# Split fp32r products for the experts' gate and up weights, a new POOL order, and the residual through DRAM

### What does this kernel compute?

```python
D_MODEL, SEQ, N_EXPERTS, D_EXPERT, MOE_BLOCK = 1024, 2048, 32, 512, 128   # 4 groups of 8 experts, two of one group per token
...
def hierarchical_moe(h, w_group, b_group, w_router, b_router, w_gate, w_up, w_down):
    B, S, D = h.shape
    T = B * S
...   # top-1 group, then top-2 experts in it: expert_ids, weights per token
    M = T * TOP_K_IN_GROUP
    flat_e = expert_ids.reshape(M)
    flat_w = weights.reshape(M)
    flat_tok = jnp.arange(M) // TOP_K_IN_GROUP
...   # pairs sorted by expert, each expert padded to whole blocks of 128
    def expert_block(args):
        xb, e = args
        a = xb @ w_gate[e]
        u = xb @ w_up[e]
        return (jax.nn.silu(a) * u) @ w_down[e]
    out = lax.map(expert_block, (buf.reshape(n_blocks, MOE_BLOCK, D), block_e))
    y_sorted = out.reshape(P, D)[dest] * w_sorted[:, None].astype(h.dtype)
    y = jax.ops.segment_sum(y_sorted, tok_sorted, num_segments=T)
    return y.reshape(B, S, D)
...
        mixed = jnp.concatenate([diff_out.reshape(B, S, DIFF_WIDTH),
                                 fox_out.reshape(B, S, FOX_WIDTH)], axis=-1) @ w_out[l]
        x = x + gt_a * rms_norm(mixed, g_post_attn[l])

        h = rms_norm(x, g_pre_ffn[l]) * (1.0 + sc_f) + sh_f
        y = hierarchical_moe(h, w_group[l], b_group[l], w_router[l], b_router[l],
                             w_gate[l], w_up[l], w_down[l])
        x = x + gt_f * rms_norm(y, g_post_ffn[l])
```

### What was edited?

Gate and up weights are loaded raw (one buffer each), and DVE splits each into an fp32r high part and an fp32r rest, in two chunks; there is one buffer for each part. PE multiplies high by high, high by rest and rest by high, accumulating in one bank. x is split likewise: ACT copies the transposed bank as high part, PE subtracts that part from the bank by a product with minus the identity, and ACT copies the rest. Down stays plain fp32, read from one raw buffer that is loaded when the last block of the expert before has left it, in two halves with a semaphore each. DVE no longer multiplies gate and up or copies hidden and y: POOL multiplies (ACT has copied up out of PSUM), ACT copies. POOL's order in a step is multiply(g), fetch(g+2), send(g-1). x1 is kept in DRAM: `merge` stores it by block, `combine` loads it again. One table of counts tells PE which loads and splits a block waits for.

```diff
-W_GATE, W_UP, W_DOWN, EXPERT_WORDS = 0, KT * F, 2 * KT * F, 2 * KT * F + FT * D
+PIECES = ("w_gate", "w_up", "w_down")
+SPLIT = PIECES[:2]
+PIECE = KT * F
+CHUNKS = 2
+CHUNK = PIECE // CHUNKS
...
-def load_expert(eng, a, t, e, slot, free=lambda name: None):
-
-    for name, at, rows, cols in (("w_gate", W_GATE, KT, F), ("w_up", W_UP, KT, F), ("w_down", W_DOWN, FT, D)):
-        free(name)
-        eng.dma_start(t.weights[:, slot, at:at + rows * cols].rearrange("p (k n) -> p k n", n=cols),
-                      a[name][0, bass.ds(e, 1)].rearrange("a (p k) n -> p (a k) n", p=P)).then_inc(t.s_w[name][slot], 16)
+def load_piece(eng, a, t, e, name):
+
+    rows = D if name != "w_down" else F
+    eng.dma_start(t.raw[name][:, :].rearrange("p (k n) -> p k n", k=rows // P),
+                  a[name][0, bass.ds(e, 1)].rearrange("a (p k) n -> p (a k) n", p=P)).then_inc(t.s_raw[name], 16)
...
+                def store(i, b):
+                    sp.wait_ge(s["x1_steps"], 2 * i + 2)
+                    sp.dma_start(t.x1[bass.ds(i * P, P), :], x1_[b][:, :]).then_inc(s_x1[b], 16)
                     sp.wait_ge(s["h2_steps"], 2 * i + 2)
                     sp.dma_start(t.h2[bass.ds(i * P, P), :], h2[:, :]).then_inc(s["h2_stored"], 16)
...
+                    if not isinstance(i, int) or i >= 2:
+
+                        dve.wait_ge(s_x1[b], (i - b) * 8)
+                        dve.wait_ge(s["x1_squares"], i - 1)
...
-                with sp.Fori(1, EXPERTS // 2) as pair:
-                    for b in range(2):
-                        e = pair * 2 + b
-
-                        prev = sp.value_load(t.cum_prev[0:1, bass.ds(e, 1)], min_val=0, max_val=MAX_BLOCKS)
-                        load_expert(sp, a, t, e, b, lambda name: sp.wait_ge(s[reader[name]], prev))
+                def reload(e, name):
+                    sp.wait_ge(s_split[name], e * CHUNKS)
+                    load_piece(sp, a, t, e, name)
+
+                def reload_down(e):
+                    ended = sp.value_load(t.cum_blocks[0:1, bass.ds(e, 1)], min_val=1, max_val=MAX_BLOCKS)
+                    sp.wait_ge(s["down_product"], ended)
+                    load_piece(sp, a, t, e, "w_down")
+
+                reload(1, "w_gate")
+                reload(1, "w_up")
+                with sp.Fori(1, EXPERTS - 1) as e:
+                    reload_down(e)
+                    reload(e + 1, "w_gate")
+                    reload(e + 1, "w_up")
+                reload_down(EXPERTS - 1)
...
-                fetch(0)
-                fetch(1)
-                total = total_blocks(pool)
-                with pool.Fori(0, total) as g:
-                    fetch(g + 2)
+                def multiply(g):
+                    pool.wait_ge(s["gate_activated"], g + 1)
+                    pool.wait_ge(s["up_copied"], g + 1)
+                    pool.wait_ge(s["hidden_turned"], g)
+                    pool.tensor_tensor(hid[:, :], gate[:, :], up_sb[:, :], ALU.mult).then_inc(s["hidden"], 1)
+
+                def send(g):
 
                     pool.wait_ge(s["y_stored"], 16 * g)
                     pool.tensor_copy(rows[:, :], t.rows[:, bass.ds(g, 1)]).then_inc(s["rows_ready"], 1)
                     pool.wait_ge(s["rows_ready"], g + 1)
-                    pool.wait_ge(s["y_copied_a"], g + 1)
-                    pool.wait_ge(s["y_copied_v"], g + 1)
+                    pool.wait_ge(s["y_copied"], 2 * g + 2)
                     pool.sem_inc(s["hold"], 1)
                     pool.indirect_dma_start(out=t.y, out_offset=bass.IndirectOffsetOnAxis(ap=rows[:, 0:1], axis=0),
                                             in_=y[:, :], in_offset=None).then_inc(s["y_stored"], 16)
+
+                fetch(0)
+                fetch(1)
+                multiply(0)
+                fetch(2)
+                total = total_blocks(pool)
+                with pool.Fori(1, total) as g:
+                    multiply(g)
+                    fetch(g + 2)
+                    send(g - 1)
+                send(last_block(pool))
...
-                            mm = pe.transpose(xtp[h][:, j * P:(j + 1) * P], xg[:, h * TPB + j::KT], t.ident)
+                            mm = pe.matmul(xtp[h][:, j * P:(j + 1) * P], xg[:, h * TPB + j::KT], t.ident, start=(j == 0), stop=(j == TPB - 1),
+                                           is_transpose=True)
                         mm.then_inc(s["x_turned"], 1)
...
+                def x_rest(g):
+                    for h in range(2):
+                        pe.wait_ge(s["x_hi"], 2 * g + h + 1)
+                        pe.matmul(xtp[h][:, :], minus[:, :], xT_hi[:, h * TPB:(h + 1) * TPB, :].rearrange("p b n -> p (b n)"),
+                                  start=False, stop=True, skip_group_check=True).then_inc(s["x_rest"], 1)
...
+                def products(bank, name, xs, cols, lo, n, ready):
+
+                    steps = PIECE // cols
+                    hi, lo_ = w_hi[name], w_lo[name]
+                    for k in range(steps):
+                        if ready is not None and k % (steps // CHUNKS) == 0:
+                            pe.wait_ge(s_split[name], ready[k // (steps // CHUNKS)])
+                        at = slice(k * cols + lo, k * cols + lo + n)
+                        pe.matmul(bank[:, :], xs[0][:, k, :], hi[:, at], start=(k == 0), stop=False)
+                        pe.matmul(bank[:, :], xs[0][:, k, :], lo_[:, at], start=False, stop=False)
+                        mm = pe.matmul(bank[:, :], xs[1][:, k, :], hi[:, at], start=False, stop=(k == steps - 1))
+                    return mm
+
+                def gate_product(g, ready):
+                    pe.wait_ge(s["x_lo"], 2 * g + 2)
                     pe.wait_ge(s["gate_activated"], g)
-                    for k in range(KT):
-                        mm = pe.matmul(gp[:, :], xT[:, k, :], weight(slot, W_GATE, F, k, 0, F), start=(k == 0), stop=(k == KT - 1))
-                    mm.then_inc(s["gate_product"], 1)
-
-                def up_product(g, slot, loads):
-                    loaded("w_up", loads)
-                    pe.wait_ge(s["hidden"], g)
-                    for k in range(KT):
-                        mm = pe.matmul(up[:, :], xT[:, k, :], weight(slot, W_UP, F, k, 0, F), start=(k == 0), stop=(k == KT - 1))
-                    mm.then_inc(s["up_product"], 1)
+                    products(gp, "w_gate", (xT_hi, xT_lo), F, 0, F, ready).then_inc(s["gate_product"], 1)
+
+                def up_product(g, ready):
+                    pe.wait_ge(s["up_copied"], g)
+                    products(up, "w_up", (xT_hi, xT_lo), F, 0, F, ready).then_inc(s["up_product"], 1)
...
+                def down_product(g, half, loads):
+                    if half == 0:
+                        pe.wait_ge(t.s_raw["w_down"], loads)
+                        pe.wait_ge(s["hidden_copied"], g + 1)
+                    pe.wait_ge(s["y_copied"], 2 * g + half - (1 if half else 0))
+                    for k in range(FT):
+                        at = slice(k * D + half * BANK, k * D + half * BANK + BANK)
+                        mm = pe.matmul(yp[half][:, :], hidT[:, k, :], t.raw["w_down"][:, at], start=(k == 0), stop=(k == FT - 1))
+                    if half:
+                        mm.then_inc(s["down_product"], 1)
+                    else:
+                        mm.then_inc(s["down_half"], 1)
...
                 with pe.Fori(1, total) as g:
-                    slot = slot_of(g)
-                    last = slot_of(g - 1)
-                    loads = loads_for(g)
-                    last_loads = loads_for(g - 1)
-                    gate_product(g, slot, loads)
+                    ready = ready_for(g)
+                    loads = down_ready(g - 1)
                     turn_hidden(g - 1)
-                    up_product(g, slot, loads)
+                    gate_product(g, ready)
+                    up_product(g, ready)
                     turn(g + 1)
-                    down_product(g - 1, last, last_loads)
+                    down_product(g - 1, 0, loads)
+                    x_rest(g + 1)
+                    down_product(g - 1, 1, loads)
...
+                def split_x(g):
+
                     for h in range(2):
                         act.wait_ge(s["x_turned"], 2 * g + h + 1)
-
                         act.wait_ge(s["up_product"], g)
-                        act.activation(xT[:, h * TPB:(h + 1) * TPB, :], xtp[h][:, :].rearrange("p (b n) -> p b n", n=P),
-                                       ACT.Copy).then_inc(s["x_copied"], 1)
+                        act.activation(wide(xT_hi, h), xtp[h][:, :], ACT.Copy).then_inc(s["x_hi"], 1)
+                    for h in range(2):
+                        act.wait_ge(s["x_rest"], 2 * g + h + 1)
+                        act.activation(wide(xT_lo, h), xtp[h][:, :], ACT.Copy).then_inc(s["x_lo"], 1)
...
                 with act.Fori(1, total) as g:
+                    copy_hidden(g - 1)
                     activate(g)
-                    copy_x(g + 1)
```

(188 more changed lines are left out.)

24 lines of the change are left out of this document (2 added, 22 removed).

### Where does the old version spend its time?

One profiled execution on the slowest core, in us unless ns is written; L12 is line 12 of the kernel. 1 busy time (PEld: TensorE's weight loads), 2 busy tenths in 40 slices (PEclk: granted clock), 3 DMA queues, 4 the chain that ended last, 5 costly groups with the idle time before them and its releaser, 6 DMA issues. The chain is left out here.

```text
span 3347.6 us, 43156 instructions
## 1 busy us (share of the span) xinstructions
PE 2919.6 (87%) x13535; PEld 2036.5 (61%) x13537; DVE 1212.5 (36%) x2830; ACT 914.6 (27%) x1637; POOL 209.7 (6%) x299
## 2 busy tenths in 40 slices
PE   5779999996999999999978994898989798899990
PEld 2457778884777789889867873443444344444440
DVE  2433231111897866756644555000000000000007
ACT  2321121111666654444443430000001000011104
POOL 0011110000000000000000000010101010011011
PEclk9989999997999999999989995998999899999995
DMA  8412223325333322322023324556564555644527
GB/s 293 170 64 97 92 88 107 105 100 158 90 100 93 84 71 85 85 76 81 25 72 112 111 84 175 227 202 249 200 236 179 227 227 234 238 161 177 199 83 301
DMA packets 128817, 481.78 MB, mean 144 GB/s; under 512 B 18236, under 2 KB 34652, under 8 KB 115104
## 3 DMA queue, kind: packets, MB, share of 16 engines
q1 hardware_dynamic: 105392, 389.57, 33.1%
q0 software_dynamic: 21168, 81.96, 6.7%
q10 hardware_dynamic: 2112, 8.39, 0.6%
HBM read 388.03 MB, written 91.83 MB: 143 GB/s over the span
## 5 line engine op out<-in xcount | busy, mean ns | idle before, releaser
L421 PE MATMUL prj_acc<-h_hi,prj_w_hi 128*128 128x512 f32 x800 | 329.4, 412 | 40.6 <-DVE prj_w_lo L598 30.3
L1614 PE MATMUL ex_yp<-ex_weights,ex_hidT 128*128 x752 | 358.0, 632 | 1.7 <-DVE ex_hidT L1683 1.7
L1590 PE MATMUL ex_gp<-ex_weights,ex_xT 128*128 x752 | 333.1, 596 | 1.8 <-ACT ex_xT L1648 1.8
L1597 PE MATMUL ex_up<-ex_weights,ex_xT 128*128 x752 | 330.5, 592 | 0.0
L421 PE MATMUL prj_acc<-h_hi,prj_w_lo 128*128 128x512 f32 x800 | 313.7, 392 | 0.0
L421 PE MATMUL prj_acc<-h_lo,prj_w_hi 128*128 128x512 f32 x800 | 313.2, 391 | 0.0
L880 PEld LDWEIGHTS fox_value<-unit_v,fox_probT 128*128 128x128 f32 x2176 | 271.7, 193 | 16.3 <-ACT fox_probT L910 6.1
L880 PE MATMUL fox_value<-unit_v,fox_probT 128*128 128x64 f32 x2176 | 276.8, 271 | 3.0 <-ACT fox_probT L910 2.6
L1614 PEld LDWEIGHTS ex_yp<-ex_weights,ex_hidT 128*128 128x128 f32 x752 | 150.9, 207 | 176.7 <-issue 176.7
L1590 PEld LDWEIGHTS ex_gp<-ex_weights,ex_xT 128*128 128x128 f32 x752 | 143.7, 191 | 182.9 <-issue 182.9
L1597 PEld LDWEIGHTS ex_up<-ex_weights,ex_xT 128*128 128x128 f32 x752 | 139.8, 191 | 157.8 <-issue 157.8
(11 more groups left out here) (260 smaller groups left out, 4186.1 us busy)
## 6 DMA issues: line engine op xcount, KB each, us to landing
ex_weights<-in_w_gate SPq DMA_DIRECT2D x32, 2048.0 KB, 12.8
ex_weights<-in_w_up SPq DMA_DIRECT2D x32, 2048.0 KB, 18.2
ex_weights<-in_w_down SPq DMA_DIRECT2D x32, 2048.0 KB, 8.8
mod_w_ada<-in_w_ada SPq DMA_DIRECT2D x12, 2048.0 KB, 7.8
prj_w_raw<-in_w_in POOLq DMA_DIRECT2D x24, 512.0 KB, 4.6
unit_q_hi<-q_hi_d SPq DMA_DIRECT2D x32, 384.0 KB, 4.7
unit_q_lo<-q_lo_d SPq DMA_DIRECT2D x32, 384.0 KB, 5.1
mod_xs<-in_x ACTq DMA_DIRECT2D x4, 2048.0 KB, 11.8
```

The source lines that it names most:

```text
L421: mm = pe.matmul(bank, a_[:, k, :], b_[:, k, rhs_cols], start=(k == 0 and a_ is w_hi[w] and b_ is h_hi), stop=(k == KT - 1 and a_ is w_lo[w]))
L1590: mm = pe.matmul(gp[:, :], xT[:, k, :], weight(slot, W_GATE, F, k, 0, F), start=(k == 0), stop=(k == KT - 1))
L1597: mm = pe.matmul(up[:, :], xT[:, k, :], weight(slot, W_UP, F, k, 0, F), start=(k == 0), stop=(k == KT - 1))
L1614: mm = pe.matmul(yp[h][:, :], hidT[:, k, :], weight(slot, W_DOWN, D, k, h * BANK, BANK), start=(k == 0), stop=(k == FT - 1))
```

### What were the times without the change?

| | |
|---|---|
| time, median of 3 runs | 3352.43 us (3344.67 to 3354.24) |
| the profiled execution: its time, its span | 3349.52 us, 3347.6 us |
| PE, DVE, ACT, POOL busy | 87%, 36%, 27%, 6% of the span |
| DMA | 481.78 MB, mean 144 GB/s |
| experts: first and last x transposes start | 2076.8 and 3241.1 us |
| weights loaded in `experts` and `route` | 96 transfers of 2,048 KB |
| granted TensorE clock, 2100 to 3200 us, by stretch | 0.92 to 1.00 of full |

### Did it help?

The edit cost 3.5% of the run time.

The kernel after takes 3466.31 us (median of 4, 3465.25 to 3469.54) against 3348.55 us before (median of 4, 3344.42 to 3354.24): the ratio is 1.0352, 95% interval 1.0332 to 1.0373. It is 118 us slower, where 3200 us was forecast.

What follows compares the result with a forecast made beforehand. The prediction took PE to set the pace in experts. Its terms, -115 (products) - 60 (gathers) + 20 (single buffers) + 10 (x1), gave -145 us and a little more from the denser PE: 3200 us, range 3120 to 3300.

Steps and rivals of the forecast that it cites:

- the term for the single buffers: In experts, gate and up raw buffers: load starts once its buffer is split, just fits a one-block period; 20 us stalls allowed.
- The other side: In experts, load and split run one after the other under contention: 33 us a cycle, about 3540 us; slower 0.07.
- The products: On PE in experts, split gate and up products, less forming x's rest, save 2.5 us a block, 115 us.
- The gathers: In experts, POOL's new order issues fetches about 7 us earlier; 60 of 110 us of PE's gather waits go.
- a little more: Unsized extra gain expected from the denser PE, beyond the sum of -145 us.
- x1 through DRAM: In combine, loading x1 adds 8.4 MB, mostly hidden by DVE: 10 us; the stores in merge hide.

### Why was the prediction wrong?

**The cause.** The load of the next expert's gate weights stood in SyncE's program behind a load of down weights that waits for the last down product of the expert before. That product runs one block behind: PE does gate(g), up(g), down(g-1), and then gate(g+1). Where expert e has a single block, the moment in which the down of e-1 ends is the moment in which PE needs the gate of e+1. Only then were the three loads issued, although DVE had freed the gate's raw buffer about 19 us earlier. PE then stood for the landing (13.6 us) and the split of the first half (3.7 us): 17 stalls, 299.9 us, one for each expert with a single block. With the gate and up loads issued ahead of the down load, and nothing else changed, the stalls before the gate came to 2.9 us and the kernel took 3133.52 us in place of 3466.31.

**The clock makes each stall dearer.** PE was idle through the stall, and in the first stretch behind it, though busy without a gap, its granted clock is 0.50 (1.2 GHz of 2.4); later it is 1.00. Windows of the kernel after, in a stall, right behind it and later:

```profile
2516.00:2533.00 17.00, 0.16 (x2) 0.00 (x0) 2.86 (x2) 0.87 (x2) 1.00 (x1) 0.60 0.96 384
2534.00:2540.00 6.00, 6.00 (x15) 4.65 (x16) 5.93 (x4) 0.00 (x0) 0.00 (x0) 0.50 0.01 3
2541.00:2555.00 14.00, 14.00 (x55) 9.44 (x54) 3.01 (x2) 3.75 (x7) 2.60 (x4) 1.00 0.12 37
```

At 0.50 the fp32r matmuls start 0.43 us apart, at 1.00 0.23 us; the slow stretch has 15 of them, which is 3 us a stall. A block of 19.6 us, 17.65 us of stall and 3 us of slow clock are the 40.3 us that a one-block expert takes in the trace (40.4). Seventeen times 20.7 us are 351 us; with the loads ahead the kernel took 333 us less (3466.31 to 3133.52), or 340 when each is set against the kernel before of its own round. The six experts that then take 21.0 to 22.4 us in place of 19.6, some 14 us, account for most of what is missing. The Trainium skill, "TensorE: Matmul & The Clock Gate", Part 1, has the array fall to 1.2 GHz when idle and return to 2.4 after sustained work; the trace agrees, with 0.50 and 1.00.

**The step that failed** is the term for the single buffers: "For experts of one block split and load just fit a period; I allow 20 us of stalls in all." The sizes in it were good or high: a gate load landed after 13.6 us (12.8 was read), and a piece was split in 7.0 us (up to 10 was allowed). The 12.8 us were the gate's alone; the up load's 18.2 us in the same profile were left aside, and did no harm. What was not worked out is when the load is issued. It was taken to start as soon as its raw buffer is split; in an engine's program it starts when everything ahead of it has been issued too, and ahead of it stood a wait for the down product. The term was 333 us, not 20. Without that wait, 20 us was a fair price: with the gate and up loads issued ahead of the down load they landed after 9.4 and 11.3 us in the median, load and split did nearly fit the period of 19.6 us, and PE waited 8.3 us for splits in all.

**The other side** was named as load and split running one after the other while loads contend, 33 us a cycle and 3540 us, inside the 0.07 given to slower. The direction was that, and the cycle of a one-block expert was even longer, 40.4 us, but contention was not what made it. With all three loads still held back by the wait for the down product and the gate load served first, the gate landed after 8.8 us in place of 13.6, the wait moved to the down load, now last, and the kernel took 3495.7 us; with the gate and up loads issued early the same buffers gave 19.6 us a cycle in most experts.

**The products** were priced at a gain of 2.5 us a block, 115 us. Two kernels show them with the other waits nearly gone: the kernel before with POOL's new order alone, and the kernel after with the gate and up loads ahead. Two transpositions of x in a row, in the first and then in the second:

```profile
2402.45 1.06 PE L1575 MATMUL ex_ext<-consts_sb,ex_xg 128*128 128x128 f32 x8
...
2424.42 1.06 PE L1575 MATMUL ex_ext<-consts_sb,ex_xg 128*128 128x128 f32 x8
```

```profile
2516.40 1.04 PE L1607 MATMUL ex_ext<-consts_sb,ex_xg 128*128 128x128 f32 x8
...
2536.02 1.04 PE L1607 MATMUL ex_ext<-consts_sb,ex_xg 128*128 128x128 f32 x8
```

An undisturbed block takes 19.6 us in place of 22.0, so the products gave 2.4 us a block, as priced. Over the stage, first to last transposition, 1024.7 us (2081.5 to 3106.2) became 933.4 (2078.4 to 3011.8): 91 us, 1.9 us a block in the mean, as six blocks took 21 to 22.4 us.

**The gathers** were to give back 60 of 110 us. POOL's order alone on the kernel before took 146 us off (3210.17 against 3355.97 us): 94 of the 102 us that PE waited for gathers in the stage went, and the clock in the middle of the stage rose from 0.95 to 1.00, which took 42 us off PE's busy time. The term was too small by 86 us, half of it the clock, for which the sum had only "a little more".

**x1 through DRAM** was priced at 10 us. Alone it cost 16 us (3372.23 against 3355.97; ratio 1.0038, 1.0019 to 1.0057), and `combine` is 16 us longer in its trace (106 against 90 us from the last move of y to the end); no cost of the stores in `merge` stands out.

**The sum, by what was measured**: -91 - 146 + 16 + 333 = +112 us, where 118 us were measured (3466.31 against 3348.55). That it closes is no test of the terms: three of them are differences along one chain of kernels, which ends at the kernel after. Without the last term the sum is -221, and the kernel after with the gate and up loads ahead was measured 222 us below the kernel before (3133.52 against 3355.97).

### What carries over to other kernels?

A queue's program is a chain: a load is issued when its own buffer is free and everything in front of it has been issued. In a pipelined loop, find for each wait in the loading engine's program the moment when it falls, in the consumer's order, and ask which later loads stand behind it; loads whose buffers come free first go first. Check it at the smallest trip count, here an expert with a single block, where the consumer of the next piece follows at once. And a gap on TensorE cost more than its length here, about 3 us of slow clock behind each stall of 17.6 us: take it into the sum, both when gaps are added and when they are removed.

### What did the runs show of the hardware?

- Loads of one queue land in the order of issue when they come as a burst: three of 2 MB, issued within about 1 us, landed after 8.8, 13.9 and 18.2 us with the gate first, and after 8.6 (down), 13.6 (gate) and 18.1 us (up) with the down first. Each place in the burst was worth 4 to 5 us. These are medians of 32 loads.
- DVE's copy of 2,048 fp32 columns into fp32r takes 1.22 us and the subtraction of the same 2.29 us, so the copy is nearly twice as fast per column.
- POOL and DVE hinder each other when both are at work. In the kernel after with the loads ahead, POOL's copy of one column of gather indices has a median of 1.17 us and POOL's multiply reached 2.27 us, a DVE subtraction reached 3.24 us, and 23 of the 128 DVE copies took 2.06 to 2.33 us; alone they take 0.18, 1.26, 2.29 and 1.22 us. Every one of POOL's copies and multiplies in the stage that had no DVE instruction beside it kept its short time. The cost was small there: PE's waits for a split came to 8.3 us. From that kernel's timeline, where POOL's copy ends within 0.1 us of the subtraction beside it:

```profile
2517.34 2.03 POOL L1572 TENSOR_TENSOR ex_hid<-ex_gate,ex_up_sb 128x512 f32<-128x512 f32 x1 [12.23 <-ACT ex_up_sb L1720]
...
2518.29 3.24 DVE L1757 TENSOR_TENSOR ex_w_gate_lo<-ex_w_gate_raw,ex_w_gate_hi 128x2048 fp32r<-128x2048 f32 x1
2519.33 2.24 POOL L1562 COPY ex_ids_now<-ids 128x1 uint32 x1
```

The Trainium skill, "GPSIMD Engine Reference", Key points, says that GpSimd shares its SBUF interfaces with VectorE and contends with instructions of two SBUF inputs or in a two-port mode; the rows agree, and the subtraction is such an instruction. The copies that slowed have one input; no run here shows in which mode they ran.
